# A two-layer diffusion backbone on eight cores: the gates' running sum carried from tile to tile as one row of the triangle product's operand

## The chip, the cores and the metric

The kernel runs on the eight cores of one Trainium2 chip, each core on its own 256 of the 2,048 latent tokens, with no exchange between cores: a core computes the recurrent state that enters its tokens from all tokens before and behind them by itself. The time is the device time in microseconds (us) of the slowest core. Engines are named as in the profile: PE (matmul) and PEld (its weight load), DVE (vector), ACT (scalar), POOL (GpSimd), SP (issues the DMAs).

## The reference

Layer 0 is a bidirectional gated linear recurrence (HGRN2), layer 1 a pooling mixer; both sit between an RMSNorm with adaLN modulation and a gated residual. What the change touches is how the state that enters a core's tokens is formed:

```
f = lb[d] + (1.0 - lb[d]) * sigmoid(f_pre);  k = 1 - f;  log_f = log(f)     # per direction d
b_c = cumsum(log_f)                                                          # along the tokens of a chunk
k_end = k * exp(b_last - b_c);  u = einsum('nck,ncv->nkv', k_end, v)         # a chunk's part of the state
state = exp(b_last) * state + u
```

Unrolled over all tokens outside the core, the state is the sum over tokens of `exp(sum of the log gates between the token and the core) * k` times `v`. So each token needs the sum of log gates of all tokens that lie nearer to the core.

## The kernel before

All outside tokens are visited nearest first, in blocks ("slots") of 256 tokens, that is two tiles of 128 tokens: slots 0 to 6 are the seven other cores' tokens, slot 7 the context backwards (CTXB), slot 8 the context forwards (CTXF); then the core's own tokens follow (pseudo-slot 9, and the head loop behind it). This part is called the head here; it is written as a list of 72 groups ("ticks"). A group is one projection of one tile to 512 columns: 24 matmuls of 512 columns, 16 with rounded weights `w_hi` (L1480, L1481) and 8 with their remainders `w_lo` (L1490). From slot 1 on, a slot has four V groups (values, positions 0 to 3) and then four F groups (gates, positions 4 to 7; tile 0 and tile 1, each in two halves of 512 columns); the context's slot 7 has its F groups first. The third and fourth F groups are those of tile 1. Each F group is a "gate unit" u.

What a unit does before the change, in order: ACT `exp(-x)` out of the PSUM bank into `e_t` (L780), DVE a clamp (L1192), ACT `ln(1+e)` into `l_t` (L796), DVE times the lower bound (L1197), ACT `ln` again (L799), DVE the difference, which is log f (L1203), DVE the rounded copy `lf_hi` (L1208), POOL the remainder `lf_lo` (L595), DVE the log of the key (L1209), and on POOL the running sum `r_cur` of all earlier tiles minus that (L602). PE then sums log f over the nearer tokens of the tile with a triangle matrix, one product of `lf_hi` and one of `lf_lo` (L1646, L1647, called "own"), DVE adds the two (L1157), ACT takes `exp` to the key `k_til` (L769), and PE forms the state's part (L1661). A second pair of products with the complement triangle ("rest", the same two lines) turns the bank into the whole tile's sum on every row, which the next tile of the slot goes on from, and which DVE adds to `r_cur` (L1170 to L1174) after a slot. Own and rest pairs and state parts stand between the high and the low half of a later group (`earlier_units`), at fixed distances: own two ticks after the unit's group, rest and state three.

DVE has other work in the same ticks, in the order in which it is written: the norm of the next slot's tokens (a diagonal, L997, which PE spreads at L1516, and L1003), the split of the next slot's tokens into `h_hi` and `h_lo` (L1015, L1018; at positions 6 and 7, for tile 0 and tile 1), without which PE can't start the next slot's tile, and the "late pieces": 36 pieces of 512 KB of the modulation weights for later stages (`ada_late`), each read by one DMA into a ring of two buffers (`raw01`) and added up by one DVE instruction (L1135, L1139, L1142). `LATE_TICKS` says at which tick each is added. SP issues a piece's DMA only when the piece two before it has been added. DVE executes strictly in the written order: a late piece that has not landed holds everything behind it.

## Time and profile before

| | |
|---|---|
| median of 3 runs | 789.88 us (779.87, 789.88, 790.41) |
| the profiled execution | 780.16 us |
| its span on the slowest core (core 6) | 778.4 us |
| spans of the eight cores | 764.7 to 778.4 us |
| mean granted TensorE clock of a core | 0.978 to 0.985 |

The span runs from the first to the last instruction of the slowest core; 1.8 us lie around it. Busy time of PE is that of pipelined matmuls, whose ends are modelled, so that PE's pace is read from starts, not from durations. In the head, which lasts from about 76 us to 516 us of the span, a group takes about 5.4 us where nothing stands between its halves. Times below are those of core 6. "Idle before" is time in which the engine had nothing to execute, with the instruction that ended it.

### The profile page before, as it was taken

The page shows a single profiled execution, that of the slowest core. Times are in us where ns is not written, and L with a number is a line of the kernel's source. Part 1 is how long each engine was busy: PE and PEld are TensorE (multiplying, and loading weights), DVE is VectorE, ACT ScalarE, POOL GpSimd, SP SyncE. Part 2 cuts the span into 40 slices and gives each one's busy share as a digit, 9 for nine tenths or more (in the row PEclk, how much of TensorE's full clock was granted, in tenths as well). Part 3 has the DMA queues.
Part 4 walks back from the last instruction along what each step waited for, and adds up shares of the span by engine and source line. Part 5 has one row for each costly group of instructions (what it writes and reads, how often), then busy time and mean ns, then how long its engine had stood idle before and what let it go on. Part 6 is the DMA issues. An engine that isn't in the chain of part 4 may idle for free.

```text
span 778.4 us, 10993 instructions; the slowest of 8 cores (764.7 to 778.4 us)
## 1 busy us (share of the span) xinstructions
PE 722.1 (93%) x4007; PEld 535.8 (69%) x4056; DVE 466.8 (60%) x748; ACT 419.9 (54%) x808; POOL 378.0 (49%) x297
## 2 busy tenths in 40 slices
PE   4888799999989999999999999996999999889986
PEld 2454576766766777776777777765999997557964
DVE  2547755865656758568577714623668767382664
ACT  2425767456654453454444554535788887364623
POOL 0000165485565203204123574663888788859860
PEclk9999799999999999999999999999999999999999
DMA  8995635144062452462432042045344434466501
GB/s 247 279 275 172 213 97 192 60 163 135 28 211 86 153 182 85 177 215 83 163 136 99 36 142 76 0 136 196 117 144 145 138 110 131 149 205 201 168 1 54
DMA packets 37477, 108.96 MB, mean 140 GB/s; under 512 B 3504, under 2 KB 12976, under 8 KB 37424
## 3 DMA queue, kind: packets, MB, share of 16 engines
...
HBM read 107.20 MB, written 1.05 MB: 139 GB/s over the span
## 4 chain that ended last, share of the span: by engine, by line
PE 36%; POOL 22%; DMA 12%; issue 11%; DVE 10%; ACT 8%; SPq 1%; POOLq 0%; DVEq 0%; ACTq 0%
PE bank L1480 8%; PE bank L1481 8%; POOL w_lo L586 7%; POOL w_lo L584 7%; PE bank L1490 7%; DMA raw<-w_pan 6%; POOL l_t L602 3%; DMA xnat<-x_nat 3%; POOL lf_lo L595 2%; ACT w_hi L700 2%; PE bank L1661 2%; PE bank L1500 2%; DMA raw<-ada_late 1%; PE bank L1501 1%; ACT xt L683 1%
## 5 line engine op out<-in xcount | busy, mean ns | idle before, releaser
L1480 PE MATMUL bank<-w_hi,h_hi 128*128 128x512 f32 x560 | 234.4, 419 | 7.5 <-ACT w_hi L700 4.4
L1481 PE MATMUL bank<-w_hi,h_lo 128*128 128x512 f32 x560 | 220.6, 394 | 0.0
L595 POOL TENSOR_TENSOR lf_lo<-e_t,lf_hi 128x512 bf16<-128x512 f32 x36 | 46.4, 1288 | 295.5 <-DVE lf_hi L1208 295.5
L584 POOL TENSOR_TENSOR w_lo<-raw,w_hi 128x512 bf16<-128x512 f32 x84 | 115.6, 1376 | 41.7 <-ACT w_hi L700 41.6
L700 ACT ACTIVATE w_hi<-raw 128x1024 fp32r<-128x1024 f32 x92 | 95.4, 1051 | 74.4 <-DMA raw<-w_pan 74.3
L1490 PE MATMUL bank<-w_lo,h_bf 128*128 128x512 bf16 x537 | 131.4, 383 | 2.4 <-POOL w_lo L586 1.0
L1480 PEld LDWEIGHTS bank<-w_hi,h_hi 128*128 128x128 f32 x560 | 106.3, 190 | 38.7 <-ACT w_hi L700 5.6
L1481 PEld LDWEIGHTS bank<-w_hi,h_lo 128*128 128x128 f32 x560 | 106.5, 190 | 22.8 <-issue 0.7
L586 POOL TENSOR_TENSOR w_lo<-raw,w_hi 128x512 bf16<-128x512 f32 x84 | 115.0, 1369 | 0.0
L1490 PEld LDWEIGHTS bank<-w_lo,h_bf 128*128 128x128 bf16 x560 | 53.8, 99 | 58.0 <-issue 6.5
L1500 PE MATMUL bank<-h_hi,w_hi 128*128 128x256 f32 x320 | 82.6, 296 | 3.0 <-ACT v_own L791 2.7
L1501 PE MATMUL bank<-h_lo,w_hi 128*128 128x256 f32 x320 | 78.1, 282 | 0.0
L1500 PEld LDWEIGHTS bank<-h_hi,w_hi 128*128 128x128 f32 x320 | 61.0, 191 | 5.0 <-ACT v_own L791 3.0
L1501 PEld LDWEIGHTS bank<-h_lo,w_hi 128*128 128x128 f32 x320 | 61.1, 191 | 0.3 <-issue 0.2
L683 ACT ACTIVATE xt<-xt,gadd,gmul 128x128 f32<-128x128 f32 x128 | 51.0, 481 | 15.8 <-DVE xt L1003 15.8
L769 ACT ACTIVATE k_til<-l_t 128x512 f32<-128x512 f32 x36 | 22.7, 630 | 55.0 <-DVE l_t L1157 55.0
L796 ACT ACTIVATE l_t<-e_t 128x512 f32<-128x512 f32 x36 | 22.7, 632 | 48.8 <-DVE e_t L1192 48.8
L1139 DVE SCALAR_TENSOR_TENSOR acc<-raw,sil,acc 128x1024 f32<-128x1024 f32 x28 | 35.9, 1282 | 14.6 <-DMA raw<-ada_late 13.6
L1192 DVE TENSOR_SCALAR e_t<-e_t 128x512 f32<-128x512 f32 x36 | 28.0, 778 | 27.4 <-ACT e_t L780 27.3
L602 POOL TENSOR_TENSOR l_t<-r_cur,l_t 128x512 f32<-128x512 f32 x28 | 42.3, 1511 | 2.8 <-DVE r_cur L1174 2.8
L1504 PE MATMUL bank<-h_bf,w_lo 128*128 128x256 bf16 x320 | 41.9, 274 | 0.0
L1661 PEld LDWEIGHTS bank<-v_sb,k_til 128*128 128x128 f32 x288 | 38.0, 193 | 1.7 <-ACT k_til L769 0.7
...
## 6 DMA issues: line engine op xcount, KB each, us to landing
raw<-w_pan SPq DMA_DIRECT2D x92, 512.0 KB, 3.7
raw<-ada_late SPq DMA_DIRECT2D x36, 512.0 KB, 4.2
acc<-w_pan SPq DMA_DIRECT2D x20, 512.0 KB, 7.2
xt<-x_turn SPq DMA_DIRECT2D x18, 512.0 KB, 4.5
ada_ring<-ada SPq DMA_DIRECT2D x16, 512.0 KB, 10.8
xnat<-x_nat SPq DMA_DIRECT2D x16, 512.0 KB, 4.8
x<-x_nat SPq DMA_DIRECT2D x2, 512.0 KB, 7.3
...
```

Source lines behind the costliest of these rows:

```text
L584: pool.tensor_tensor(w_lo[:, b, 2 * q, :], raw(i)[:, 0:HALF], w_hi[:, b, 2 * q, :].bitcast(FP32), ALU.subtract)
L586: pool.tensor_tensor(w_lo[:, b, 2 * q + 1, :], raw(i)[:, HALF:2 * HALF], w_hi[:, b, 2 * q + 1, :].bitcast(FP32), ALU.subtract).then_inc(s[ ...
L595: pool.tensor_tensor(lf_lo[:, u % 3, :], e_t[:, u % 2, :], lf_hi[:, u % 3, :].bitcast(FP32), ALU.subtract).then_inc(s["f_lo"], 1)
L602: pool.tensor_tensor(l_t[:, u % 2, :], r[:, half * HALF:(half + 1) * HALF], l_t[:, u % 2, :], ALU.subtract).then_inc(s["f_gr"], 1)
L683: ins = act.activation(xt[:, n % 2, k, :], xt[:, n % 2, k, :], ACT.Identity, scale=gmul[:, row, k:k + 1], bias=gadd[:, row, k:k + 1])
L700: act.activation(w_hi[:, PANEL_BUF[n], 2 * q:2 * q + 2, :], raw(i).rearrange("p (k n) -> p k n", n=HALF), ACT.Copy).then_inc(s["hi_done"], 1)
L1480: pe.matmul(dst, hi[:, k, c], w_hi[:, b, k, :], start=(k == 0), stop=False)
L1481: pe.matmul(dst, lo[:, k, c], w_hi[:, b, k, :], start=False, stop=False)
L1490: ins = pe.matmul(dst, bf[:, k, c], w_lo[:, b, k, :], start=False, stop=(k == KT - 1))
L1500: pe.matmul(dst, w_hi[:, b, k, c], h_hi[:, k, :], start=(k == 0), stop=False)
L1501: pe.matmul(dst, w_hi[:, b, k, c], h_lo[:, k, :], start=False, stop=False)
L1661: ins = pe.matmul(bank[U0 + half][:, c], k_til[:, u % 2, c], v_sb[:, tile, half * HALF + j * P:half * HALF + (j + 1) * P], start=(first an ...
```

## The change

The rest pair is left out for all units but those of tile 0 in slot 0 and in CTXB: 28 of 32 pairs. In its place the first row of the triangle product's operand, `e_t[0:1]`, is overwritten with a carried row before it is rounded, so that the triangle product adds the running sum of the earlier tiles by itself; row 0 of the triangle is set to ones for that. The carried rows (`row`, five of 1x512) are made by DVE: each unit's own first row is saved (L1239), the carried row is copied in (L1245), and after the own product the tile's total is read from the bank's first row and added (`carry_over`, L1175). For CTXB's two tile-0 units a third product, ones times the row, is issued instead. POOL's subtraction from `r_cur` and DVE's updates of `r_cur` and `r_fwd` on 128 rows go.

Around that: the gate's clamp now comes first and is done by DVE out of PSUM into `g_t` (L1227), and ACT's `exp` reads it; the key's log becomes one subtraction at the own product (L1202). The split's low half `h_lo` and the late pieces come after a unit's `lf_hi`, no longer inside its wait for ACT. The own pair of tile-1 units of slots 1 to 5 (`turned_late`) stands behind the whole group, and their key and state one tick later. `LATE_TICKS` moves the late pieces out of the F ticks: per slot 4 to 6 from positions 0,0,1,1,2,2,3,3,4,5 to 0,0,1,1,1,2,2,2,3,3, and the six extra ones from ticks 27, 27, 28, 29, 35, 43 to 27, 27, 35, 43, 50, 51.

```diff
 def has_rest(u):
     _, slot, o, _, _ = GROUPS[UNITS[u]]
-    return o == 0 or slot < NOTHER
+    return o == 0 and slot in (0, CTXB)
+def turned_late(u):
+    _, slot, o, _, _ = GROUPS[UNITS[u]]
+    return o == 1 and 1 <= slot < NOTHER - 1
...
-KEY_TICK = {u: tick_of(g) + (3 if u in (4 * CTXB + 2, 4 * CTXB + 3) else 2) for u, g in enumerate(UNITS)}
-U_TICK = {u: tick_of(g) + (5 if u // 4 == CTXB else 3) for u, g in enumerate(UNITS)}
+KEY_TICK = {u: tick_of(g) + (3 if turned_late(u) or u in (4 * CTXB + 2, 4 * CTXB + 3) else 2) for u, g in enumerate(UNITS)}
+U_TICK = {u: tick_of(g) + (5 if u // 4 == CTXB else 4 if turned_late(u) else 3) for u, g in enumerate(UNITS)}
...
-LATE_TICKS = sorted([27, 27, 28, 29, 35, 43] + [8 * _s + _p for _s in range(4, NOTHER) for _p in (0, 0, 1, 1, 2, 2, 3, 3, 4, 5)])
+LATE_TICKS = sorted([27, 27, 35, 43, 50, 51] + [8 * _s + _p for _s in range(4, NOTHER) for _p in (0, 0, 1, 1, 1, 2, 2, 2, 3, 3)])
...
-                    if slot > 0:
-                        pool.wait_ge(s["f_g"], u + 1)
-                        pool.wait_ge(s["r_done"], 2 * (min(slot, NOTHER) - 1) + half + 1)
-                        r = r_fwd if slot == CTXF else r_cur
-                        pool.tensor_tensor(l_t[:, u % 2, :], r[:, half * HALF:(half + 1) * HALF], l_t[:, u % 2, :], ALU.subtract
-                                           ).then_inc(s["f_gr"], 1)
...
+            def carry_over(u):
+                if u not in ROW_OUT:
+                    return
+                _, slot, o, half, _ = GROUPS[UNITS[u]]
+                total = row[0:1, ROW_OUT[u], :]
+                after(saved[u])
...
+                ins = dve.tensor_tensor(total, bank[X0 + half][0:1, :], total, ALU.add)
...
                 if kind == "F":
                     u = UNIT_OF[t]
+                    e, l, g = e_t[:, u % 2, :], l_t[:, :], g_t[:, u % 2, :]
+                    dve.wait_ge(s["grp_done"], t + 1)
+                    need(dve, "kk", u - 1)
+                    dve.tensor_scalar(g, ps[:, :], X_MIN, None, ALU.max).then_inc(s["f_clamp"], 1)
+                    for k_u in units_at(KEY_TICK, t):
+                        carry_over(k_u)
                     for n in chunk_split(t):
                         split_chunk(n, ("hi",))
-                    dve.wait_ge(s["f_exp"], u + 1)
-                    dve.tensor_scalar(e_t[:, u % 2, :], e_t[:, u % 2, :], CLAMP, None, ALU.min).then_inc(s["f_clamp"], 1)
...
                     dve.wait_ge(s["f_l1"], u + 1)
                     dve.tensor_tensor(e, e, bound_row(slot)[:, c], ALU.mult).then_inc(s["f_m"], 1)
+                    dve.tensor_tensor(g, g, l, ALU.add).then_inc(s["f_g"], 1)
+                    dve.wait_ge(s["f_l2"], u + 1)
+                    dve.tensor_tensor(e, e, l, ALU.subtract).then_inc(s["f_lf"], 1)
+                    dve.wait_ge(s["f_lf"], u + 1)
+                    if u in ROW_OUT:
+                        saved[u] = mark(dve.tensor_copy(row[0:1, ROW_OUT[u], :], e_t[0:1, u % 2, :]))
+                    if u in ROW_IN and slot != CTXB:
...
+                        step(dve.tensor_copy(e_t[0:1, u % 2, :], row[0:1, ROW_IN[u], :]))
...
+                    dve.tensor_copy(lf_hi[:, u % 2, :], e).then_inc(s["f_hi"], 1)
                     for n in chunk_split(t):
                         split_chunk(n, ("lo",))
                     for late in late_pieces(t):
                         late_piece(late)
...
+                if spread:
+                    pe.wait_ge(s["carry"], half + 1)
+                    ins = pe.matmul(x, ones[0:1, :], row[0:1, ROW_IN[u], :], start=False, stop=True, skip_group_check=True)
...
                 wide_group(t, bank[t % 3][:, :], tokens, tile, between=earlier_units,
                            bf_count=rounded_count(n) if n >= 2 else 0)
+                for u in units_at(OWN_TICK, t):
+                    if turned_late(u):
+                        decay_sums(u, "own")
```

Where instructions move on DVE in slot 5, from the second token diagonal to the first gate unit. Before (`diag` is the norm's diagonal, `acc<-raw` a late piece, `xt` the norm):

```order
L997 TENSOR_SCALAR diag<-ident,rstd 128x128
L1142 TENSOR_TENSOR acc_91<-acc_91,raw_65 128x1024
L1135 TENSOR_SCALAR acc_69<-raw_65,sil 128x1024
L1174 TENSOR_TENSOR r_cur<-r_cur,bank 128x512
L1003 TENSOR_TENSOR xt<-xt,bank 128x1024
L1139 SCALAR_TENSOR_TENSOR acc_69<-raw_65,sil,acc_69 128x1024 x2
L1003 TENSOR_TENSOR xt<-xt,bank 128x1024
L1139 SCALAR_TENSOR_TENSOR acc_69<-raw_65,sil,acc_69 128x1024 x3
L1192 TENSOR_SCALAR e_t<-e_t 128x512
```

The same stretch of DVE with the change:

```order
L1016 TENSOR_SCALAR diag<-ident,rstd 128x128
L1158 SCALAR_TENSOR_TENSOR acc_91<-raw_65,sil,acc_91 128x1024 x2
L1161 TENSOR_TENSOR acc_91<-acc_91,raw_65 128x1024
L1202 TENSOR_TENSOR k_til<-bank,g_t 128x512
L1175 TENSOR_TENSOR row<-bank,row 1x512
L1022 TENSOR_TENSOR xt<-xt,bank 128x1024
L1154 TENSOR_SCALAR acc_69<-raw_65,sil 128x1024
L1158 SCALAR_TENSOR_TENSOR acc_69<-raw_65,sil,acc_69 128x1024 x2
L1022 TENSOR_TENSOR xt<-xt,bank 128x1024
L1158 SCALAR_TENSOR_TENSOR acc_69<-raw_65,sil,acc_69 128x1024 x3
L1227 TENSOR_SCALAR g_t<-bank 128x512
```

Nine late pieces stand between the diagonal and the first clamp instead of seven, and a key and a carry instead of a sum.

The third gate unit of a slot on DVE, from the earlier unit's key to the end of the unit. Before:

```order
L1157 TENSOR_TENSOR l_t<-bank,l_t 128x512
L1015 CAST h_hi<-xt 128x8x128
L1192 TENSOR_SCALAR e_t<-e_t 128x512
L1197 TENSOR_TENSOR e_t<-e_t,lb_row 128x512
L1018 TENSOR_TENSOR h_lo<-xt,h_hi 128x8x128
L1203 TENSOR_TENSOR e_t<-e_t,l_t 128x512
L1208 CAST lf_hi<-e_t 128x512
L1209 SCALAR_TENSOR_TENSOR l_t<-bank,l_t 128x512
```

The same unit with the change:

```order
L1202 TENSOR_TENSOR k_til<-bank,g_t 128x512
L1227 TENSOR_SCALAR g_t<-bank 128x512
L1175 TENSOR_TENSOR row<-bank,row 1x512
L1034 CAST h_hi<-xt 128x8x128
L1233 TENSOR_TENSOR e_t<-e_t,lb_row 128x512
L1234 TENSOR_TENSOR g_t<-g_t,l_t 128x512
L1236 TENSOR_TENSOR e_t<-e_t,l_t 128x512
L1239 COPY row<-e_t 1x512
L1245 COPY e_t<-row 1x512
L1249 CAST lf_hi<-e_t 128x512
L1037 TENSOR_TENSOR h_lo<-xt,h_hi 128x8x128
```

`h_lo` went from the fifth place to the last, behind two row copies.

PE in the first V group of a slot, from the last high product on. Before (own of the third unit, rest of the second, state of the second):

```order
L1481 MATMUL bank<-w_hi,h_lo 128x512
L1646 MATMUL bank<-lf_hi,tri_r 128x512
L1647 MATMUL bank<-lf_lo,tri_b 128x512
L1646 MATMUL bank<-lf_hi,tri_r 128x512
L1647 MATMUL bank<-lf_lo,tri_b 128x512
L1661 MATMUL bank<-v_sb,k_til 128x128 x4
L1490 MATMUL bank<-w_lo,h_bf 128x512 x8
```

The same group with the change:

```order
L1525 MATMUL bank<-w_hi,h_lo 128x512
L1705 MATMUL bank<-v_sb,k_til 128x128 x4
L1534 MATMUL bank<-w_lo,h_bf 128x512 x8
L1687 MATMUL bank<-lf_hi,tri_r 128x512
L1688 MATMUL bank<-lf_lo,tri_b 128x512
```

The rest pair is gone, and the own pair stands behind the group.

## Rows read from the trace of the kernel before

**Rows 1.** The page: busy time and share of the span of each engine.

```profile
PE 722.1 (93%) x4007; PEld 535.8 (69%) x4056; DVE 466.8 (60%) x748; ACT 419.9 (54%) x808; POOL 378.0 (49%) x297
```

**Rows 2.** PE in order of time, slot 5's third V group: start us, duration us.

```profile
327.15 0.40 PE L1646 MATMUL bank<-lf_hi,tri_r 128*128 128x512 f32 x1
...
327.61 1.05 PE L1661 MATMUL bank<-v_sb,k_til 128*128 128x128 f32 x8
328.50 0.39 PE L1516 MATMUL bank<-diag,ones 128*128 128x128 f32 x2
```

**Rows 3.** PE in order of time: first groups of slots 5 and 6, and one own pair.

```profile
308.99 0.50 PE L1480 MATMUL bank<-w_hi,h_hi 128*128 128x512 f32 x1
...
351.45 0.50 PE L1646 MATMUL bank<-lf_hi,tri_r 128*128 128x512 f32 x1 [0.75 <-POOL lf_lo L595]
...
361.54 0.50 PE L1480 MATMUL bank<-w_hi,h_hi 128*128 128x512 f32 x1 [0.43 <-DVE h_lo L1018]
...
414.14 0.58 PE L1480 MATMUL bank<-w_hi,h_hi 128*128 128x512 f32 x1
```

**Rows 4.** DVE in order of time, slot 4's F groups to slot 5's.

```profile
293.38 0.42 DVE L1192 TENSOR_SCALAR e_t<-e_t 128x512 f32<-128x512 f32 x1
...
297.96 1.13 DVE L1192 TENSOR_SCALAR e_t<-e_t 128x512 f32<-128x512 f32 x1
...
303.56 0.68 DVE L1157 TENSOR_TENSOR l_t<-bank,l_t 128x512 f32<-128x512 f32 x1
...
307.71 1.22 DVE L1018 TENSOR_TENSOR h_lo<-xt,h_hi 128x1024 fp32r<-128x1024 f32 x1
...
329.00 0.29 DVE L997 TENSOR_SCALAR diag<-ident,rstd 128x128 f32<-128x128 f32 x1 [4.00 <-PE bank L1516]
329.20 1.22 DVE L1142 TENSOR_TENSOR acc<-acc,raw 128x1024 f32<-128x1024 f32 x1
...
334.48 2.67 DVE L1139 SCALAR_TENSOR_TENSOR acc<-raw,sil,acc 128x1024 f32<-128x1024 f32 x2 [1.67 <-DMA raw<-ada_late]
...
340.00 1.28 DVE L1139 SCALAR_TENSOR_TENSOR acc<-raw,sil,acc 128x1024 f32<-128x1024 f32 x1 [1.72 <-DMA raw<-ada_late]
...
345.98 0.42 DVE L1192 TENSOR_SCALAR e_t<-e_t 128x512 f32<-128x512 f32 x1
347.09 0.69 DVE L1197 TENSOR_TENSOR e_t<-e_t,lb_row 128x512 f32<-128x512 f32 x1 [0.70 <-ACT l_t L796]
347.70 1.28 DVE L1139 SCALAR_TENSOR_TENSOR acc<-raw,sil,acc 128x1024 f32<-128x1024 f32 x1
```

**Rows 5.** DVE in order of time: slots 3, 4 and 6, the same two instructions; a small copy.

```profile
240.13 0.42 DVE L1192 TENSOR_SCALAR e_t<-e_t 128x512 f32<-128x512 f32 x1
...
276.25 0.28 DVE L997 TENSOR_SCALAR diag<-ident,rstd 128x128 f32<-128x128 f32 x1 [4.23 <-PE bank L1516]
...
381.58 0.29 DVE L997 TENSOR_SCALAR diag<-ident,rstd 128x128 f32<-128x128 f32 x1 [4.82 <-PE bank L1516]
...
396.08 0.42 DVE L1192 TENSOR_SCALAR e_t<-e_t 128x512 f32<-128x512 f32 x1
...
413.30 0.16 DVE L1244 COPY gadd<-bank 128x8 f32<-128x8 f32 x1
```

**Rows 6.** Groups by line: count, busy us, mean ns of one, idle before.

```profile
L1203 DVE TENSOR_TENSOR e_t<-e_t,l_t 128x512 f32<-128x512 f32 x36 | 25.0, 695 | 9.1 <-ACT e_t L799 9.1
L1209 DVE SCALAR_TENSOR_TENSOR l_t<-bank,l_t 128x512 f32<-128x512 f32 x36 | 24.6, 683 | 0.0
L796 ACT ACTIVATE l_t<-e_t 128x512 f32<-128x512 f32 x36 | 22.7, 632 | 48.8 <-DVE e_t L1192 48.8
L1208 DVE CAST lf_hi<-e_t 128x512 fp32r<-128x512 f32 x36 | 16.3, 453 | 1.2
L602 POOL TENSOR_TENSOR l_t<-r_cur,l_t 128x512 f32<-128x512 f32 x28 | 42.3, 1511 | 2.8 <-DVE r_cur L1174 2.8
```

**Rows 7.** The page's DMA issues: KB each, median us to landing.

```profile
raw<-ada_late SPq DMA_DIRECT2D x36, 512.0 KB, 4.2
```

More of the change, by code:

```diff
@@ L152 @@
         X_OPS["own", _u] = len(X_OPS) + 1
+ROW_IN, ROW_OUT, CARRY, CARRY_OF = {}, {}, {}, {}
+_last, _free = {}, [2, 3, 4]
+for _u, _g in enumerate(UNITS):
+    _, _slot, _o, _half, _ = GROUPS[_g]
+    if _slot == CTXF and _o == 0:
+        if _half == 0:
+            _free = [2, 3, 4]
+        _last[_half] = (_half, None)
+    if 0 < _slot < CTXB or _slot == CTXF or _slot == CTXB and _o == 0:
+        ROW_IN[_u], CARRY_OF[_u] = _last[_half]
+    if _slot == 0 and _o == 1 or 0 < _slot < CTXB or _slot == CTXF and _o == 0:
+        ROW_OUT[_u] = _free.pop(0)
+        if _u in ROW_IN and ROW_IN[_u] > 1:
+            _free.append(ROW_IN[_u])
+        _last[_half] = (ROW_OUT[_u], _u)
+for _t in range(G_HEAD):
+    for _u in units_at(KEY_TICK, _t):
+        if _u in ROW_OUT:
+            CARRY[_u] = len(CARRY) + 1
 CHUNK_AT = {}
@@ L1142, in late_piece @@
                     dve.tensor_tensor(a[:, :], a[:, :], raw(i), ALU.add).then_inc(s["late_acc"], 1)
+            saved, carry_at, fwd_at = {}, {}, {}
+            def carry_over(u):
[4 more added lines that the diff above has]
+                after(saved[u])
+                if slot == CTXF and half == 0:
+                    dve.wait_ge(s["x_ops"], X_OPS["own", UNIT_AT[CTXB, 0, 1]])
+                ins = dve.tensor_tensor(total, bank[X0 + half][0:1, :], total, ALU.add)
+                if o == 1 and slot < NVAR:
+                    step(ins)
+                    keep, sw = (col[0:1, q + slot:q + slot + 1] for q in (C_KEEP, C_SW))
+                    fwd = row[0:1, half, :]
+                    if slot == 0:
+                        ins = dve.tensor_scalar(fwd, total, sw, None, ALU.mult)
+                    else:
+                        after(fwd_at[half])
+                        ins = dve.scalar_tensor_tensor(fwd, total, sw, fwd, ALU.mult, ALU.add)
+                    fwd_at[half] = mark(ins)
+                    after(fwd_at[half])
+                    ins = dve.tensor_scalar(total, total, keep, None, ALU.mult)
+                if slot == NOTHER - 1 and o == 1:
+                    ins.then_inc(s["carry"], 1)
+                else:
+                    carry_at[u] = mark(ins)
             for t in range(G_HEAD):
@@ new lines, in _ @@
+                    dve.wait_ge(s["f_g"], k_u + 1)
+                    need(dve, "u_done", k_u - 1)
+                    dve.tensor_tensor(k_til[:, k_u % 2, :], bank[X0 + GROUPS[UNITS[k_u]][3]][:, :], g_t[:, k_u % 2, :],
+                                      ALU.subtract).then_inc(s["kk"], 1)
+                    if kind != "F":
+                        carry_over(k_u)
+                    if k_u == 3:
+                        step(dve.tensor_copy(tri_r[0:1, 0, :], ones[0:1, :]))
+                        dve.tensor_copy(tri_b[0:1, 0, :], ones[0:1, :]).then_inc(s["tri_done"], 1)
@@ L1631, in decay_sums @@
                 x = bank[X0 + half][:, :]
-                first = part == "own" and o == 0
+                first = part == "own" and (o == 0 or slot not in (0, CTXB))
+                spread = part == "own" and o == 0 and slot == CTXB
                 if part == "rest":
@@ L1639, in decay_sums @@
                         pe.wait_ge(s["v_out"], 4)
-                    if o == 0 and slot > 0:
-                        if slot < CTXF:
-                            pe.wait_ge(s["r_done"], 2 * (slot - 1) + half + 1)
-                        else:
-                            pe.wait_ge(s["kk"], u - 1)
-                pe.matmul(x, tri_r[:, m, :], lf_hi[:, u % 3, :], start=first, stop=False, skip_group_check=True)
-                pe.matmul(x, tri_b[:, m, :], lf_lo[:, u % 3, :], start=False, stop=True, skip_group_check=True
-                          ).then_inc(s["x_ops"], 1)
+                    if slot == 1:
+                        pe.wait_ge(s["tri_done"], 2)
+                pe.matmul(x, tri_r[:, m, :], lf_hi[:, u % 2, :], start=first, stop=False, skip_group_check=True)
+                ins = pe.matmul(x, tri_b[:, m, :], lf_lo[:, u % 2, :], start=False, stop=not spread, skip_group_check=True)
+                if spread:
+                    pe.wait_ge(s["carry"], half + 1)
+                    ins = pe.matmul(x, ones[0:1, :], row[0:1, ROW_IN[u], :], start=False, stop=True, skip_group_check=True)
+                ins.then_inc(s["x_ops"], 1)
             def state_parts(u):
@@ L1689, in earlier_units @@
                     for u in units_at(OWN_TICK, t):
[L1690 removed]
+                        if not turned_late(u):
+                            decay_sums(u, "own")
                     for u in units_at(U_TICK, t):
```

79 lines of the change are left out of this document (26 added, 53 removed).

## The prediction

> **What bounds the kernel now.** I read the page's busy shares first. PE is busy for 93% of the span [rows 1], which suggests that anything taken off PE shortens the kernel. PE's own order in the head says so for slots 1 to 3: its groups follow each other almost without idle time. The question is whether that holds where the change moves most, in slots 4 to 6, so I read PE's first group of slots 5 and 6 next [rows 3]. At 361.54 PE had stood idle for 0.43 us, and what ended it was DVE's `h_lo`, the low half of slot 6's tokens; at 351.45 it had stood for 0.75 us until POOL's remainder of the first gate unit came, which follows DVE's `lf_hi`. At 308.99 PE starts slot 5 at the moment at which DVE's `h_lo`, begun at 307.71 for 1.22, ends [rows 3, 4]. So in these slots DVE and PE already run in step, and the time of a slot is that of a loop through both.
>
> I cut that loop into three legs, by DVE's order and PE's:
> - A, from the clamp of the first F unit on DVE to the start of the next slot on PE: 293.38 to 308.99, 15.6 us. In it DVE does the first unit in 4.6 (to 297.96), the second in 5.6 (to 303.56), and the third as far as `h_lo` in 5.4 (to 308.93) [rows 3, 4].
> - B, from there to the second token diagonal on DVE, which waits 4.00 us for PE's spread of the first (L1516): 308.99 to 329.00, 20.0 us [rows 3, 4].
> - C, from that diagonal through the late pieces and two norms to the next first clamp: 329.00 to 345.98, 17.0 us [rows 4].
>
> Together 52.6 us. Within C, DVE waits for the landing of late pieces (1.67 before 334.48, 1.72 before 340.00), so a late piece costs DVE not its own 1.28 but the pace of the ring of two buffers: a DMA takes 4.2 us to land [rows 7] and is issued only when the piece two before is added. From 334.48 to 347.70 there are five steps from piece to piece, 2.64 us each [rows 4].
>
> **The change part by part.** The sum is made against the profiled execution, 780.16 us with a span of 778.4. The lowest run, 779.87, agrees with it; the median, 789.88, and the highest lie 10 us above, and nothing in this one trace says why. I forecast on the scale of the profiled run and leave room for those 10 us at the upper end.
>
> *Rest pairs out.* A pair takes PE 0.46 us, from 327.15 to 327.61, and a state part 0.89, to 328.50 [rows 2]. 28 pairs are 12.9 us of PE time. The two added products of ones and the row are fp32 of 512 columns; a state part is four fp32 products of 128 columns, so I take its 0.89 for each: 1.8 us, in slot 7, on PE's path. The own pair moved behind its group costs PE the same there.
>
> *POOL's subtraction out.* 28 times 1.51 us [rows 6], but no one on the path waits for it: it precedes only the key, and the weight remainders behind it are needed a group later. I count nothing; if that cover were wrong it could give back a few tenths of a us in slots 1 to 3.
>
> *A gate unit on DVE.* With the change DVE does, one after the other: clamp out of PSUM (as the PSUM-reading L1209, 0.68); wait for ACT's `exp` and `ln`, one after the other (before, the wait for one `ln` was 0.70 [rows 4], and one more ACT operation is 0.63 [rows 6]: 1.33); times the bound 0.69 [rows 4]; wait for the second `ln` 0.70, in which the new key subtraction hides; the difference 0.69; save the row; copy the row in; `lf_hi`, 0.45, of which the next instruction overlaps 0.08. The two row copies are the unknown: no row shows an operation on one partition with 512 elements. The nearest rows are the cast of 128x512, 0.45 [rows 6], and a copy of 128x8, 0.16 [rows 5]; an upper end is the 0.70 of a two-operand instruction. I take 0.45, since the same 512 elements pass per partition. A unit is then 0.68 + 1.33 + 0.69 + 0.70 + 0.69 + 0.45 + 0.45 + 0.37 = 5.4 us. The third unit has a key subtraction in front (0.61 to the next start) and `h_lo` behind (1.22); its carry (0.68, as the adds from PSUM) and `h_hi` hide in the 1.33 of waiting. That makes 7.2, and leg A becomes 5.4 + 5.4 + 7.2 = 18.0, 2.4 more than before.
>
> The Trainium skill (VectorE: DVE Perf Modes, The TRN2 errata) counts a vector instruction as a fixed part plus the elements per partition, whatever the number of partitions; by its figures a row copy is an estimated 0.33 us, and leg A would be 17.3. That rule speaks against the change's premise that a row is a small thing; no run so far has such a row.
>
> *Leg B.* Three rest pairs go (1.4), and one of three state parts moves behind the diagonal (0.9): 20.0 - 2.3 = 17.7. The own pairs and state parts left in it wait for nothing: in the order above, the units they need end on DVE some us before PE reaches them.
>
> *Leg C.* The late pieces that stood in the waits of F units now stand all in C: nine instead of seven in slots 4 and 5, ten instead of six in slot 6. At 2.64 each that is 5.3 us more in slots 4 and 5 and 10.6 in slot 6. The sum over `r_cur` goes and a key and a carry come, 0.6 more, inside the waits for landing; I count nothing, with 0.6 a slot as the other end. So C is 22.3, and in slot 6 14.5 (381.58 to 396.08 [rows 5]) + 10.6 = 25.1. Behind these pieces stand the key of the fourth unit, both norms and the first clamp, and PE waits for each of them: for the key and the norm at its fourth V group, for the first unit's `lf_lo`, then for `h_lo`.
>
> *The sum.* Slots 1 to 3 stay PE's: by 240.13, slot 3's first clamp [rows 5], ten rest pairs (4.6) are gone. `h_lo` there now ends 18.0 after the first F group, and PE's own way from there to the next slot is three groups of 5.4, two own pairs and a state part, also 18.0, so I put 0.2 a slot on it, twice: 235.9. From there to slot 4's second diagonal it was 36.1 (to 276.25); with 2.4 more and 2.3 less, 272.1. Slot 5's is 272.1 + 22.4 + 18.0 + 17.7 = 330.2 (before 329.0); slot 6's 330.2 + 22.3 + 18.0 + 17.7 = 388.2 (before 381.6). Slot 7 starts at 388.2 + 25.1 + 18.0 = 431.3, where PE before, then free of DVE, started at 414.14 [rows 3]: 17.2 later. Behind that five more rest pairs go (2.3) and the two row products come (1.8): 16.7. What follows (heads, pooling layer) starts later by as much and is left as it is. 780.2 + 16.7 = 797 us.
>
> **The rivals.** *PE sets the time throughout.* PE's saving is then the gain: 12.9 - 1.8 = 11.1, 769 us. For it speaks the busy share [rows 1]; against it the idle time that DVE ended already before [rows 3]. It decides only if leg A and leg C grow by no more than what B and PE give back, 2 us a slot; the row copies alone use that up. The Trainium skill (Perfetto Trace Analysis, Identifying the Most-Contended Engine) takes the engine with the highest occupancy as the one to relieve first; by that rule this rival is the forecast, and the rows on PE's idle time are what I set against it.
>
> *The late pieces cost only their own time.* If landings in C hide behind each other, each added piece is 1.28: C grows by 2.6 and in slot 6 by 5.1. Then 272.1 + 19.7 + 35.7 = 327.5, + 19.6 + 35.7 = 382.8, + 19.6 + 18.0 = 420.4, 6.3 later than before, 5.8 after the rest: 786 us. For it: with norms and keys between the pieces a DMA has more to hide behind. Against it: DVE waits for landings already with seven.
>
> *The ring falls in step.* If both buffers are emptied together and reload together, two pieces cost one landing and two additions, 4.2 + 2.6 = 6.8 us. Nine pieces, two of them waiting ready, are then 2.6 + 3.5 x 6.8 = 26.4, ten are 29.8: 4.1, 4.1 and 4.7 more than in my sum, 810 us. The pair that DVE takes at 334.48 in one run shows that it happens; the single ones after it show that it doesn't last.
>
> **How the numbers follow.** The forecast has a chance of 0.55, PE throughout 0.11, own time only 0.22, the ring in step 0.12. About 2% is what a measurement of this kernel can tell from no change: 15.6 us on 780.2. The forecast lies just above it; with the row copies between 0.16 and 0.70 (24 of them in four legs A: 7 us less to 6 more) about 0.68 of its chance lies above 2%, and with the ring in step that makes 0.49. Faster by over 2% would need more than the whole 11.1 of PE and both waits of slot 5 at once: 0.04. The rest, 0.47, is within 2%. The range reaches from 780, which leaves out PE throughout and the lowest part of own time only, to 814, which holds the forecast with 10 us for the upper group of runs, and the ring in step.
>
> **What would show it.** In the profile after: PE's first group of slots 5, 6 and 7 with idle time of some us ended by DVE's `h_lo`; 22 us from the second diagonal to the first clamp in slots 4 and 5 and 25 in slot 6, with DVE's idle time in it ended by landings; row copies near 0.45; a gate unit near 5.4, the third near 7.2; 28 pairs fewer on PE; POOL's idle time larger, and nothing gained from it. The forecast is wrong if DVE reaches the first clamp of slots 5 and 6 no later than PE ends the group: then C did not grow, and PE throughout holds. It is wrong in size if a late piece's step differs from 2.64.

## The result and the profile after

| | kernel before | with the change |
|---|---|---|
| median | 784.88 us (777.11 to 790.41, 4 runs) | 815.15 us (810.23 to 820.86, 4 runs) |
| ratio | | 1.0438, 95% interval 1.0384 to 1.0491 |
| the profiled execution, its span | 780.16 us, 778.4 (core 6) | 811.11 us, 809.3 (core 0) |
| spans of the cores | 764.7 to 778.4 | 795.6 to 809.3 |

The change made the kernel slower by 4.4%, some 34 us; forecast were 797 us, 780 to 814. The profiled executions, on whose scale the forecast was made, are 31 us apart. Two of the change's four runs, 819.19 and 820.86, show a lower granted clock on some cores (0.933 to 0.944) and lift its median above 811. The page after, with the row that answers to [rows 1] and the groups that the reading below needs:

```profile
PE 729.4 (90%) x4004; PEld 534.3 (66%) x4004; DVE 498.5 (62%) x822; ACT 422.6 (52%) x808; POOL 347.8 (43%) x265
...
L1524 PE MATMUL bank<-w_hi,h_hi 128*128 128x512 f32 x560 | 234.9, 419 | 18.3 <-DVE h_lo L1037 10.3
...
L1705 PE MATMUL bank<-v_sb,k_til 128*128 128x128 f32 x288 | 40.5, 286 | 11.5 <-ACT k_til L789 11.5
```

PE's share of the span fell from 93% to 90%. It stood 10.3 us for `h_lo` and 11.5 for the key `k_til`. PE in order of time (start us, duration us; answers to [rows 3]; L1524 is the old L1480, L1687 the own pair, L1705 the state):

```profile
175.00 1.86 PE L1705 MATMUL bank<-v_sb,k_til 128*128 128x128 f32 x8 [2.58 <-ACT k_til L789]
...
230.17 1.16 PE L1705 MATMUL bank<-v_sb,k_til 128*128 128x128 f32 x8 [0.94 <-ACT k_til L789]
...
263.03 0.50 PE L1524 MATMUL bank<-w_hi,h_hi 128*128 128x512 f32 x1 [2.31 <-DVE h_lo L1037]
...
323.84 0.50 PE L1524 MATMUL bank<-w_hi,h_hi 128*128 128x512 f32 x1 [2.33 <-DVE h_lo L1037]
...
349.11 1.89 PE L1705 MATMUL bank<-v_sb,k_til 128*128 128x128 f32 x8 [2.24 <-ACT k_til L789]
...
371.12 0.49 PE L1687 MATMUL bank<-lf_hi,tri_r 128*128 128x512 f32 x1 [2.81 <-POOL lf_lo L623]
...
382.65 0.50 PE L1524 MATMUL bank<-w_hi,h_hi 128*128 128x512 f32 x1 [2.32 <-DVE h_lo L1037]
...
383.22 0.39 PE L1524 MATMUL bank<-w_hi,h_hi 128*128 128x512 f32 x1
383.45 0.59 PE L1525 MATMUL bank<-w_hi,h_lo 128*128 128x512 f32 x1
383.83 0.63 PE L1524 MATMUL bank<-w_hi,h_hi 128*128 128x512 f32 x1
384.26 0.63 PE L1525 MATMUL bank<-w_hi,h_lo 128*128 128x512 f32 x1
...
446.00 0.50 PE L1524 MATMUL bank<-w_hi,h_hi 128*128 128x512 f32 x1 [0.64 <-DVE h_lo L1037]
```

Slots 4 to 7 begin at 263.03, 323.84, 382.65 and 446.00: 60.8, 58.8 and 63.4 us a slot, 52.6 to 52.8 before. In each PE waits in three places: for `h_lo` at the start, for the fourth unit's key at the fourth V group (349.11), for `lf_lo` at the third F group (371.12). DVE in order of time (answers to [rows 4, 5]; L1016 is the token diagonal, L1158 a late piece, L1227 the clamp that opens a unit):

```profile
217.27 1.72 DVE L1184 SCALAR_TENSOR_TENSOR row<-row,col 1x512 f32<-1x512 f32 x1
...
244.55 0.68 DVE L1227 TENSOR_SCALAR g_t<-bank 128x512 f32<-128x512 f32 x1
...
282.39 0.29 DVE L1016 TENSOR_SCALAR diag<-ident,rstd 128x128 f32<-128x128 f32 x1 [4.88 <-PE bank L1560]
...
305.36 0.68 DVE L1227 TENSOR_SCALAR g_t<-bank 128x512 f32<-128x512 f32 x1
...
341.60 0.29 DVE L1016 TENSOR_SCALAR diag<-ident,rstd 128x128 f32<-128x128 f32 x1 [4.91 <-PE bank L1560]
341.80 2.67 DVE L1158 SCALAR_TENSOR_TENSOR acc<-raw,sil,acc 128x1024 f32<-128x1024 f32 x2
...
362.96 1.29 DVE L1158 SCALAR_TENSOR_TENSOR acc<-raw,sil,acc 128x1024 f32<-128x1024 f32 x1 [1.62 <-DMA raw<-ada_late]
364.16 0.68 DVE L1227 TENSOR_SCALAR g_t<-bank 128x512 f32<-128x512 f32 x1
...
368.85 0.42 DVE L1245 COPY e_t<-row 1x512 f32<-1x512 f32 x1
369.30 0.43 DVE L1249 CAST lf_hi<-e_t 128x512 fp32r<-128x512 f32 x1
369.64 0.68 DVE L1227 TENSOR_SCALAR g_t<-bank 128x512 f32<-128x512 f32 x1
...
381.38 1.22 DVE L1037 TENSOR_TENSOR h_lo<-xt,h_hi 128x1024 fp32r<-128x1024 f32 x1
...
401.99 0.29 DVE L1016 TENSOR_SCALAR diag<-ident,rstd 128x128 f32<-128x128 f32 x1 [4.88 <-PE bank L1560]
...
427.52 0.68 DVE L1227 TENSOR_SCALAR g_t<-bank 128x512 f32<-128x512 f32 x1
```

The three legs of the prediction can be read off, from these rows and PE's (the slowest core of either kernel, which is core 6 before and core 0 after):

| | predicted | measured, slots 4, 5, 6 |
|---|---|---|
| B, slot start to second diagonal | 17.7 | 19.36, 17.76, 19.34 |
| C, second diagonal to first clamp | 22.3, 22.3, 25.1 | 22.97, 22.56, 25.54 |
| A, first clamp to next slot start | 18.0 | 18.48, 18.49, 18.48 |
| slot 3's first clamp | 235.9 | 244.55 |
| slot 7's start | 431.3 | 446.00 |
| from there to the span's end | 363.8 | 363.3 |

So the loop of slots 4 to 6 was sized nearly right, and 8.65 of the 14.7 us that were missed lie ahead of slot 3's first clamp. Slots 1 to 3 last 53.2, 56.8 and 56.8 us (before 50.8, 52.5, 54.9).

PE in stretches (from:to, length, busy (instructions), granted clock as a share of 2.4 GHz, DMA share, GB/s): slots 2 to 6, then pieces of slot 6's and slot 5's first groups:

```profile
149.00:206.00 57.00, 52.48 (x236) 0.94 0.33 111
206.00:263.00 57.00, 51.69 (x236) 0.97 0.26 93
263.00:324.00 61.00, 55.03 (x253) 0.94 0.37 130
324.00:383.00 59.00, 51.63 (x238) 0.97 0.38 134
383.00:446.00 63.00, 56.21 (x252) 0.92 0.39 134
...
383.65:386.80 3.15, 3.15 (x8) 0.50 0.96 317
...
323.84:330.40 6.56, 6.56 (x33) 1.00 0.77 235
```

After 2.32 us of idle time PE ran at 0.50, that is 1.2 GHz, from 383.65 to 386.80: a matmul each 0.43 us instead of 0.23. After the same idle time at 323.84 it kept 2.4 GHz. Where it fell, leg B is 1.6 us longer, in slots 4 and 6 (in slot 4 the granted clock was 0.79 from 263.00 to 271.30).

### The profile page after: what moved, and what is told of

The parts are those of the page before. It is cut to its first block, busy times and chain, and to the rows that moved or that the text cites. A ratio compares the mean times of both kernels' runs of the same rounds, so it can differ in the third digit from the quotient of the medians.

```text
span 809.3 us, 10969 instructions; the slowest of 8 cores (795.6 to 809.3 us)
## 1 busy us (share of the span) xinstructions
PE 729.4 (90%) x4004; PEld 534.3 (66%) x4004; DVE 498.5 (62%) x822; ACT 422.6 (52%) x808; POOL 347.8 (43%) x265
## 3 DMA queue, kind: packets, MB, share of 16 engines
HBM read 107.20 MB, written 1.05 MB: 134 GB/s over the span
## 4 chain that ended last, share of the span: by engine, by line
PE 33%; DVE 21%; DMA 13%; ACT 13%; POOL 13%; issue 6%; SPq 1%; DVEq 0%; ACTq 0%; POOLq 0%
PE bank L1524 6%; PE bank L1525 6%; DMA raw<-ada_late 5%; PE bank L1534 5%; POOL w_lo L616 5%; POOL w_lo L614 5%; DMA raw<-w_pan 4%; DMA xnat<-x_nat 3%; DVE e_t L1233 2%; PE bank L1544 2%; PE bank L1545 2%; DVE e_t L1236 2%; ACT e_t L818 2%; DVE g_t L1227 2%; PE bank L1548 2%
## 5 line engine op out<-in xcount | busy, mean ns | idle before, releaser
L1524 PE MATMUL bank<-w_hi,h_hi 128*128 128x512 f32 x560 | 234.9, 419 | 18.3 <-DVE h_lo L1037 10.3
L623 POOL TENSOR_TENSOR lf_lo<-e_t,lf_hi 128x512 bf16<-128x512 f32 x36 | 63.1, 1752 | 357.2 <-DVE lf_hi L1249 357.2
L1534 PE MATMUL bank<-w_lo,h_bf 128*128 128x512 bf16 x560 | 140.5, 396 | 1.0 <-POOL w_lo L616 1.0
L1524 PEld LDWEIGHTS bank<-w_hi,h_hi 128*128 128x128 f32 x560 | 107.2, 191 | 50.6 <-DVE h_lo L1037 13.8
L789 ACT ACTIVATE k_til<-k_til 128x512 f32<-128x512 f32 x36 | 22.6, 628 | 91.7 <-DVE k_til L1202 91.7
L1705 PE MATMUL bank<-v_sb,k_til 128*128 128x128 f32 x288 | 40.5, 286 | 11.5 <-ACT k_til L789 11.5
L1705 PEld LDWEIGHTS bank<-v_sb,k_til 128*128 128x128 f32 x288 | 39.0, 199 | 15.9 <-ACT k_til L789 13.6
L800 ACT ACTIVATE e_t<-g_t 128x512 f32<-128x512 f32 x36 | 22.7, 631 | 50.1 <-DVE g_t L1227 50.1
L1158 DVE SCALAR_TENSOR_TENSOR acc<-raw,sil,acc 128x1024 f32<-128x1024 f32 x28 | 35.9, 1282 | 20.1 <-DMA raw<-ada_late 19.5
L1016 DVE TENSOR_SCALAR diag<-ident,rstd 128x128 f32<-128x128 f32 x16 | 7.0, 438 | 51.0 <-ACT rstd L693 35.7
## 6 DMA issues: line engine op xcount, KB each, us to landing
ada_ring<-ada SPq DMA_DIRECT2D x16, 512.0 KB, 10.3
```

What stands on the lines that cost most here:

```text
L623: pool.tensor_tensor(lf_lo[:, u % 2, :], e_t[:, u % 2, :], lf_hi[:, u % 2, :].bitcast(FP32), ALU.subtract).then_inc(s["f_lo"], 1)
L1524: pe.matmul(dst, hi[:, k, c], w_hi[:, b, k, :], start=(k == 0), stop=False)
L1534: ins = pe.matmul(dst, bf[:, k, c], w_lo[:, b, k, :], start=False, stop=(k == KT - 1))
L1705: ins = pe.matmul(bank[U0 + half][:, c], k_til[:, u % 2, c], v_sb[:, tile, half * HALF + j * P:half * HALF + (j + 1) * P], start=(first an ...
```

## The experiments

Ratios are to the kernel before, with 95% intervals; 1% is 7.8 us. What a run takes off the change is the difference of two ratios, and good to 6 to 9 us either way. Medians are those of the eight cores in one profiled execution. Theory L, my own, says that the loop of DVE and PE decides, and in it the order on DVE; W that the sum of DVE's work decides in whatever order; K that the late key at the fourth V group does.

**Late pieces back at their old ticks** (`late_old`).

```diff
-LATE_TICKS = sorted([27, 27, 35, 43, 50, 51] + [... (0, 0, 1, 1, 1, 2, 2, 2, 3, 3)])
+LATE_TICKS = sorted([27, 27, 28, 29, 35, 43] + [... (0, 0, 1, 1, 2, 2, 3, 3, 4, 5)])
```

> The changed kernel with the late pieces back at their old ticks, nothing else. Theory L (the legs): the loop of DVE and PE decides, and in it the place of the late pieces. Leg C loses two pieces in slots 4 and 5 and up to four in slot 6 at 2.64 us each, leg A gets two back at 1.28: 2.7 + 2.7 + 8 = 13 us less, 798 on the scale of the profiled run of the changed kernel (811.1). Theory W (DVE's work): the sum of what DVE has to do in a slot decides, in whatever order; the same pieces stay on the same engine: 0 to 2 us less, 810.

Measured: 1.0267 (1.0176 to 1.0358), 13 us less than the change's 1.0438. L's figure, though the profiled execution, 805.77, is only 5.3 less. C fell to 16.4 (14.8 in slot 6), A rose to 20.87. By medians slots 4 to 6 gain 11.8 us; slots 1 to 3 lose 5, half of it as A rose in slot 3 too, where two pieces came back and which L had left out.

**The kernel before with the new ticks** (`before_new_late`): the same line the other way round, in the kernel before.

> The kernel before with the new ticks of the late pieces, nothing else. Theory L: C grows by 5.3 in slots 4 and 5 and 10.6 in slot 6, A loses 1.2 in each: 17 us more than the kernel before, 797 on the scale of its profiled run (780.2). Theory W: no change, 780.

Measured: 1.0276 (1.0171 to 1.0380), 22 us more than before. DVE in slot 5, second diagonal and first clamp:

```profile
334.01 0.29 DVE L997 TENSOR_SCALAR diag<-ident,rstd 128x128 f32<-128x128 f32 x1 [4.00 <-PE bank L1516]
...
358.04 0.42 DVE L1192 TENSOR_SCALAR e_t<-e_t 128x512 f32<-128x512 f32 x1
```

C is 24.0 instead of 17.0 [rows 4] with not one row copied. By medians slots 4 to 6 take 17.3 us more, L's 17. Put into the kernel before, the ticks alone cost more than half of the change's loss; taken out of the change, they give back two fifths of it. W is out.

**`h_lo` directly behind `h_hi`** (`lo_first`).

```diff
-                        split_chunk(n, ("hi",))
+                        split_chunk(n)
                     dve.wait_ge(s["f_l1"], u + 1)
...
-                    for n in chunk_split(t):
-                        split_chunk(n, ("lo",))
```

> The changed kernel with h_lo directly behind h_hi instead of behind lf_hi. Theory L: the six waits of PE for h_lo at the starts of slots 2 to 7 (1.57, 0.55, 2.31, 2.33, 2.32, 0.64) go, 9.7 us, and up to 3 us of lower clock behind them: 798 to 801. Theory W: DVE does the same instructions; 0 to 1 us less, 810 to 811.

Measured: 1.0335 (1.0250 to 1.0420), 8 us less than the change. Near L; the interval touches that of the change. PE no longer stands for `h_lo`, but longer for the key: in slots 2 and 3 a mean of 3.0 and 1.5 us over the eight cores, 1.6 and 0.5 with the change. By medians slots 1 to 3 gain only 0.8.

**No later tile 1** (`no_turn`).

```diff
-    return o == 1 and 1 <= slot < NOTHER - 1
+    return False
```

> The changed kernel without the later own pairs, keys and states of tile 1 (turned_late never true). Theory K (the late key): PE's waits for the fourth unit's key at its fourth V group (2.58, 0.94, 2.93, 2.24, 2.80 in slots 2 to 6) are on the path everywhere, and with them 3 us of waits for the norm: 11 to 14 us less, 797 to 800. Theory L: in slots 4 to 6 DVE, held by landings, is late whether PE waits there or not; only slots 2 and 3 gain, 3.5 and 2 of clock: 5 us less, 806. Theory W: no change, 811.

Measured: 1.0342 (1.0236 to 1.0448), 7.5 us less, between K and L and not set apart from the change by the interval. The place tells more than the time. By medians slot 2 took 51.6 us instead of 55.5 and slot 3 53.6 instead of 56.1, slot 1 the same (50.4, 50.5), and slots 4 to 6 together gained nothing (183.5, with the change 181.0). The late key costs in slots 2 and 3; K is out for slots 4 to 6.

**Late pieces of F ticks in the wait for the first ln** (`late_in_wait`): `late_old`, and

```diff
+                    for late in late_pieces(t):
+                        late_piece(late)
                     dve.wait_ge(s["f_l1"], u + 1)
...
-                    for late in late_pieces(t):
-                        late_piece(late)
```

> The changed kernel with the late pieces at their old ticks, and in an F tick ahead of the wait for ACT's first ln instead of behind lf_hi. With the old ticks alone leg A was 20.87 in slots 3 to 6, 2.4 over that of the changed kernel: the two pieces of the F ticks, 1.28 each. Theory L: DVE stands for 1.36 in that wait, so a piece hides in it and A returns to 18.5: 2.4 in four slots, 9 to 10 us less than with the old ticks alone, 1.014 of the kernel before. Theory W: DVE does the same work; no change from 1.027.

Measured: 1.0140, with an interval of 0.98 to 1.05: the figure fits, and proves nothing by itself. In its profile A is 19.7, 19.1 and 18.9 in slots 4 to 6, not 20.87 and not quite 18.5.

**All three undone, the row kept** (`three_back`, `three_back_again`): `late_in_wait`, `lo_first` and `no_turn` together.

> As the last, and h_lo behind h_hi, and no later tile 1: what is left of the change is the row in place of the rest pairs and the gate's new order. Theory L: the three gains add (13 with 9 more for the pieces, 8, 7 us): A 17.5, B 18.6, C 16.4, a slot of 52.5 as in the kernel before; 0.99 to 1.01 of it. Theory W: DVE is left with the same sum of work, so no more than the 0.017 of the old ticks comes back: 1.02 to 1.03.

> The same kernel as three_back, beside the two others on one chip. Theory L: 1.000 to 1.010, as measured. It stands for the row alone with the pieces where they were.

Measured: 1.0049 (0.9995 to 1.0102), and on another chip 0.9986 (0.9940 to 1.0032). W's 1.02 to 1.03 is out. The loss is gone with the row still in place; the separate gains (13, 10, 8, 7.5) add up to 38 us, and 31 to 35 came.

**Without the two row copies** (`no_rows`, `no_rows_again`). The running sum and each tile's own first row are left out of the result.

```diff
-                        saved[u] = mark(dve.tensor_copy(row[0:1, ROW_OUT[u], :], e_t[0:1, u % 2, :]))
...
-                        step(dve.tensor_copy(e_t[0:1, u % 2, :], row[0:1, ROW_IN[u], :]))
...
+                    if u == min(ROW_OUT):
+                        step(dve.memset(row[0:1, :, :], 0.0))
```

> The changed kernel without the two copies of 1x512 in each unit (the row is set to zero once; the running sum of a tile's own row is left out, and nothing is carried into the triangle product). It prices the row. Theory L: 0.97 a unit, three units in leg A, 2.9, of which PE gives back what it stands for h_lo: 2.3 in slots 4 to 6, less in 2 and 3, 9 us less than the changed kernel: 1.032 of the kernel before. If the row is a small thing beside the places of the pieces and of h_lo, as theory W has it for single instructions: below 3 us, 1.04.

> The same kernel as no_rows, whose comparison was too wide (0.98 to 1.05). Its profile had leg A at 15.6 in slots 3 to 6 instead of 18.5, 2.9 each, and slots 1 to 3 at 49.4, 50.2, 51.9 on one core and 49.4, 54.5, 53.8 on another. If the row costs only its 0.97 a unit where leg A decides (slots 3 to 6, as in the prediction's sum): 11 to 12 us less than the changed kernel, 1.029. If it also takes slots 1 and 2 out of PE's hands and with them some of PE's clock: 18 to 22 less, 1.016 to 1.020.

Measured: 1.0162 (0.98 to 1.05), then 1.0167 (1.0105 to 1.0229): 21 us less than the change (15 to 28), for 56 copies of 0.42 us, 23 us of DVE's time. The 9 us expected at first were too few; by medians slots 1 to 3 gain 9.0 us and slots 4 to 6 8.2. DVE in slot 4 from the first clamp to `h_lo`:

```profile
297.77 0.68 DVE L1226 TENSOR_SCALAR g_t<-bank 128x512 f32<-128x512 f32 x1
...
302.27 0.69 DVE L1226 TENSOR_SCALAR g_t<-bank 128x512 f32<-128x512 f32 x1
...
312.09 1.22 DVE L1037 TENSOR_TENSOR h_lo<-xt,h_hi 128x1024 fp32r<-128x1024 f32 x1
```

A unit is 4.50 instead of 5.48, and PE starts slot 5 at 313.59, 15.8 after the clamp instead of 18.5, with no idle time. From slot 1's start to slot 3's first clamp it took 139.3 us (142.1 in the profile of `no_rows`); the change took 148.4.

**The kernel before without the 28 rest pairs** (`before_no_rest`, `no_rest_again`). The sum then lacks the rows that the complement adds.

```diff
-    return o == 0 or slot < NOTHER
+    return o == 0 and slot in (0, CTXB)
...
-                    dve.wait_ge(s["x_ops"], X_OPS["rest", before])
+                    dve.wait_ge(s["x_ops"], X_OPS["own", before])
...
+                    if o == 1 and not has_rest(u - 2):
+                        pe.wait_ge(s["kk"], u - 1)
```

> The kernel before without the 28 rest pairs (the running sum then lacks the rows that the complement would add), all else as it was. It prices what PE's saving is worth by itself. If PE paces the head: 12.9 us less, 0.983. Theory L: B shortens by 1.4 in slots 4 to 6 and after slot 6 by 2.3; in slots 1 to 3 the stream of weights and DVE hold PE, and little comes: 5 to 8 us less, 0.990 to 0.994.

> The same kernel as before_no_rest, whose comparison was too wide to read. If PE paces the head: 0.983. Theory L: 0.990 to 0.994 (that profile showed B at 18.6 instead of 20.0 in slots 4 to 6, with A and C unchanged).

Measured: the first gave no comparison that could be read; the second 0.9911 (0.9863 to 0.9960). Of PE's 12.9 us 7 come out (3 to 11), as L had it; PE throughout had 0.983. B is 18.6 in slots 4 to 6, 1.4 less than before; slots 2 and 3 gained nothing (medians 52.7 and 53.1 us, before 52.1 and 53.2). The Trainium skill (Perfetto Trace Analysis, Identifying the Most-Contended Engine) takes the engine with the highest occupancy as the one to relieve first, and for TensorE it wants the rate of floating-point work or the share of weight loads rather than matmul time. Here PE leads by matmul time (93%) and by weight loads (69%) [rows 1], and it gave back about half of what was taken from it.

**New ticks, first try** (`best_ticks`, `before_ticks`): `three_back`, and the kernel before, with

```diff
+LATE_TICKS = sorted([28, 29, 43] + [... (0, 0, 1, 1, 1, 1, 2, 2, 3, 4, 5)])
...
+                early = late_pieces(t)[:2] if t % 8 == 1 else []
+                for late in early:
+                    late_piece(late)
                 for n in chunk_jobs(t, 0):
                     if n > 3:
                         chunk_diag(n)
```

> The change with h_lo behind h_hi, no later tile 1, late pieces of F ticks in the wait for the first ln, and new ticks: per slot 4 to 6 at positions 0,0,1,1,1,1,2,2,3,4,5 (two of position 1 ahead of the second token diagonal, where DVE stands 4.9 us for PE's spread), two in slot 3's F ticks, one at 43. Theory L: leg C is left with five pieces at 2.64, 13.2, which is what PE needs there too (13.9): a slot of 18.6 + 13.9 + 17.5 = 50, 2.5 to 3 less than with three_back in three slots and 2 in slot 3: 0.990 to 0.996 of the kernel before. Theory W: no change from 1.005.

> The kernel before with the same ticks (and the same two pieces ahead of the second diagonal), nothing else. Theory L: C 17.0 becomes 13.9 in slots 4 and 5, 14.5 stays about 13.9 in slot 6, and slot 3's first clamp comes 2 us sooner: 6 to 9 us less, 0.988 to 0.992. If PE paces the head or theory W holds: no change, 1.00. Whether the row is worth anything is the difference of this run and best_ticks.

Measured: 1.0107 (1.0050 to 1.0163) and 1.0125 (1.0067 to 1.0183). Both misses, on the slower side. DVE of `best_ticks` in slot 4:

```profile
264.81 2.67 DVE L1158 SCALAR_TENSOR_TENSOR acc<-raw,sil,acc 128x1024 f32<-128x1024 f32 x2
...
271.06 2.67 DVE L1158 SCALAR_TENSOR_TENSOR acc<-raw,sil,acc 128x1024 f32<-128x1024 f32 x2 [2.39 <-DMA raw<-ada_late]
273.65 0.28 DVE L1016 TENSOR_SCALAR diag<-ident,rstd 128x128 f32<-128x128 f32 x1
```

Pieces taken two at a time are reloaded two at a time, 6.25 us from pair to pair, and the second diagonal stands behind the pair: B grew to 21.8 and 23.0 in slots 4 and 6. This is the ring in step, one of the rivals.

**Pieces spread over the slot** (`spread_pieces`, `before_spread`): `three_back`, and the kernel before, with

```diff
+LATE_TICKS = sorted([28, 29, 30, 31, 35, 43] + [... (0, 0, 1, 1, 2, 2, 4, 5, 6, 7)])
```

> As three_back, with the late pieces spread over the slot: at 28, 29, 30, 31 (slot 3's F ticks), 35, 43, and per slot 4 to 6 at positions 0,0,1,1,2,2,4,5,6,7; in an F tick each stands behind h_lo in the wait for the first ln. Theory L: leg C holds four or five pieces instead of seven, 12 to 13, under PE's own 13.9, and no two landings more than before meet in it; the pieces at positions 6 and 7 lie behind h_lo and delay only DVE's slack in leg B. Slots 4 to 6 are 50 to 51 instead of 52.5 to 54.5, slot 3 52 instead of 55.8: 10 to 13 us less than three_back, 0.988 to 0.993 of the kernel before. Theory W: 1.005.

> The kernel before with the same ticks, nothing else. Theory L: C falls from 17 to 13.9 in slots 4 and 5 and the first clamp of slot 3 comes sooner; B stays 20, with its rest pairs: 6 to 8 us less, 0.990 to 0.993, so that the row is worth nothing, or up to 0.005. Theory W: 1.00.

Measured: 0.9870 (0.9796 to 0.9944) and 0.9927 (0.9886 to 0.9967). DVE of `spread_pieces` in slot 5:

```profile
321.36 0.29 DVE L1016 TENSOR_SCALAR diag<-ident,rstd 128x128 f32<-128x128 f32 x1 [2.20 <-ACT rstd L693]
...
334.03 0.69 DVE L1227 TENSOR_SCALAR g_t<-bank 128x512 f32<-128x512 f32 x1 [0.63 <-PE bank L1532]
```

C is 12.7, and the clamp of slots 4 to 6 now waits for PE (0.63 here). This version is faster than both kernels, than the one before by 1.3% (0.6 to 2.0). Of that, before with the same ticks has 0.7%; whether the row adds the rest can't be told, since the intervals overlap.

## Why the prediction missed

**What held.** DVE and PE run in step in slots 4 to 6, and the legs came out within 0.7 us where PE's clock stayed up (the table above). A row copy takes 0.42 us where I took 0.45, a unit 5.48 (364.16 to 369.64) where I had 5.4, the third 7.4 where I had 7.2. The pace of landings held: C with nine or ten pieces was 0.3 to 0.7 over the forecast. From slot 7 on the saving was as small as I had it. (The sum takes C of slot 4 as 22.4, where it had worked out 22.3; nothing hangs on it.)

The estimate of 0.33 us for a row copy, by the Trainium skill (VectorE: DVE Perf Modes, The TRN2 errata), was too low. That the number of partitions doesn't count, the trace agrees with: 0.42 for the copy of one row, 0.43 for the cast of 128 (369.30).

**The step that failed: "Slots 1 to 3 stay PE's".** From slot 1's start to slot 3's first clamp I forecast 138.0 us (97.87 to 235.9), 4.2 less than before; it took 148.4 (96.19 to 244.55). By medians of the eight cores it went from 140.5 to 143.7. Two things are in this.

One is leg A, 2.4 us. I set two times of 18.0 us against each other, DVE's from the first clamp to `h_lo`, and PE's own from the end of its first F group, and put 0.2 on a slot. DVE's time starts later, and is longer. Slot 2, before and after:

```profile
182.80 0.58 PE L1480 MATMUL bank<-w_hi,h_hi 128*128 128x512 f32 x1
...
184.69 0.46 DVE L1192 TENSOR_SCALAR e_t<-e_t 128x512 f32<-128x512 f32 x1 [4.71 <-ACT e_t L780]
...
201.25 0.58 PE L1480 MATMUL bank<-w_hi,h_hi 128*128 128x512 f32 x1
```

```profile
187.29 0.58 PE L1524 MATMUL bank<-w_hi,h_hi 128*128 128x512 f32 x1
...
187.68 0.69 DVE L1227 TENSOR_SCALAR g_t<-bank 128x512 f32<-128x512 f32 x1 [3.64 <-PE bank L1534]
...
206.19 0.50 PE L1524 MATMUL bank<-w_hi,h_hi 128*128 128x512 f32 x1 [0.55 <-DVE h_lo L1037]
```

The two clamps are not the same event. The old one follows ACT's `exp` and comes 1.9 us behind PE's start of the next group, the new one reads the bank itself and comes 0.39 behind it. So the legs are compared from PE's start: in slot 2 18.45 before and 18.90 after, in slot 1 18.45 and 19.91. PE alone needs 17.99 there once the rest pair is gone (slots 1 and 2 of `no_rows_again`), the 18.0 that I had. The excess is 0.9 us in slot 2 and 1.9 in slot 1, where I put 0.2 each.

The other, 7.9 us, is the way from a slot's start to that group. I let all of the eight rest pairs in it come off, and put nothing on PE's waits and its clock, since I had read that PE's groups follow each other there almost without idle time. PE had stood for the norm in slots 2 and 3 already:

```profile
175.57 0.46 PE L1516 MATMUL bank<-diag,ones 128*128 128x128 f32 x2 [1.50 <-DVE xt L1003]
...
228.84 0.46 PE L1516 MATMUL bank<-diag,ones 128*128 128x128 f32 x2 [2.23 <-DVE xt L1003]
```

In slots 1 to 3 together this way took 102.96 us before and 107.15 after: 3.7 less for the pairs, 4.5 more of waits (8.2 instead of 3.7), and an estimated 3.4 more of clock (below). Of the waits 3.5 are the fourth unit's key, at 175.00 and 230.17 above, and 1.0 the norm. In these slots the second diagonal waits for the norm's statistics on ACT, and these for a landing; ACT in slot 3:

```profile
225.99 1.06 ACT L690 ACTIVATE xnat<-xnat 128x1024 f32<-128x1024 f32 x1 [6.75 <-DMA xnat<-x_nat]
```

A PE that comes sooner waits longer there. `no_rest_again` shows it with the pairs alone: slots 2 and 3 gained nothing.

So the size of a copy was right, and the number of copies on the path was wrong. I priced 24 of the 56 at 10.8 us; leaving them out gave 21 by the ratios. By the profiles of the slowest cores 13.3 of that is leg A over six slots, and 2.9 leg B of slots 4 to 6, where the clock then stayed up.

**A wait that I saw and priced in the wrong slots.** I wrote that PE waits for the fourth unit's key at the fourth V group, and counted it inside leg C of slots 4 to 6. `no_turn` shows that there it costs next to nothing, since DVE is late anyway. In slots 2 and 3 it does cost: the key stands behind the second diagonal (in slot 3 until 227.74), and PE stood 2.58 and 0.94 for it. Medians, from the start of slot 1 to that of slot 4, and from there to that of slot 7 (my forecast was 2.3 less and 19.4 more than before):

| us | slots 1 to 3 | slots 4 to 6 |
|---|---|---|
| kernel before | 156.7 | 158.0 |
| the change | 162.2 | 181.0 |
| `no_turn` | 156.1 | 183.5 |
| `no_rows_again` | 153.2 | 172.8 |
| `lo_first` | 161.4 | 177.3 |
| `late_old` | 167.2 | 169.2 |
| `before_new_late` | 155.4 | 175.3 |
| `no_rest_again` | 155.4 | 153.6 |

**What was not in the sum.** PE's clock. Behind slot 3 it took 1.6 us in each of slots 4 and 6, half of the 6 us that were missed there. Ahead of it, the stretches in the result show 0.94 in slot 2 and 0.97 in slot 3; the kernel before, slots 2 and 3:

```profile
149.00:201.00 52.00, 50.26 (x239) 1.00 0.37 122
201.00:256.00 55.00, 52.54 (x241) 0.97 0.33 115
```

PE at 0.50 needs about twice as long, so a stretch loses its length times what its mean clock lacks from 1: an estimate of 3.4 and 1.7 us with the change, 0 and 1.7 before. The fall in slot 2 came behind the wait for the key: 0.50 from 175.30 to 182.10. The spread of the cores goes with it. Slot 2 of the change took 52.7 and 53.0 us on the two that kept 2.4 GHz in it, 54.2 on two that lost 1.7 us by this estimate, 56.8 to 57.8 on three that lost 3.4, and 58.4 on the one that lost 5.1.

**The rivals.** PE throughout is refuted (`no_rest_again`, and the idle time). Own time only is refuted by C. The ring in step gave 810 and the time came out at 811, but not for its reason: in the change's own slot 5 only the first two pieces went as a pair.

**What stays open.** How much of the loss in slots 1 to 3 is the later key's and how much the copies': undoing either gives back 6 to 9 us there by the medians, and 7.8 were missed, so the two are not shares that add up. That the copies make the key later still is argued, not shown. Why the clock falls behind one wait and not behind another is open too. The kernel with only the rows in place of the rest pairs, and the old order of the gate unit, was not tried.
